# Memory keys and values, the w_glu unit and the new token's maxima moved among the attention heads

**Profile.** The page is one execution under the profiler, slowest core; times in us unless marked ns, Lnnn a source line. Parts: engine busy times, 40 slices in busy tenths (PEclk is TensorE's granted clock), DMA queues, the critical chain, the costliest instruction groups (busy, mean ns, idle before and its releaser), DMA issues. The chain is left out here.

```text
span 988.8 us, 14385 instructions; the slowest of 8 cores (969.1 to 988.8 us)
## 1 busy us (share of the span) xinstructions
PE 902.6 (91%) x5446; PEld 693.1 (70%) x5446; DVE 585.9 (59%) x961; ACT 305.7 (31%) x612; POOL 143.2 (14%) x214
## 2 busy tenths in 40 slices
PE   6989999999998999999988979999999996856897
PEld 6869888798887988888766757666566663335684
DVE  6555275573745647367787735677778853775323
ACT  6442251412314123142242210444444353041200
POOL 1136400000000000000001000221233340033000
PEclk9998999999999999999989989999999997755787
DMA  8435143351432724438174876598589315820211
GB/s 228 171 99 130 55 138 80 99 139 67 129 77 88 140 70 132 70 113 180 33 182 142 84 196 158 116 211 178 127 197 204 87 33 157 253 67 1 64 43 64
DMA packets 113613, 118.75 MB, mean 120 GB/s; under 512 B 66814, under 2 KB 82792, under 8 KB 112010
## 3 DMA queue, kind: packets, MB, share of 16 engines
q1 hardware_dynamic: 109498, 110.38, 45.3%
q10 hardware_dynamic: 2736, 4.29, 1.6%
q0 software_dynamic: 1312, 3.18, 1.4%
HBM read 84.00 MB, written 33.81 MB: 119 GB/s over the span
## 5 line engine op out<-in xcount | busy, mean ns | idle before, releaser
L1275 PE MATMUL banks<-x_hi,w_hi 128*128 128x512 f32 x488 | 196.9, 403 | 7.1 <-DVE x_lo L914 4.7
L1275 PE MATMUL banks<-x_lo,w_hi 128*128 128x512 f32 x488 | 194.4, 398 | 0.0
L1275 PE MATMUL banks<-x_hi,w_lo 128*128 128x512 f32 x488 | 194.2, 398 | 0.0
L1275 PE MATMUL banks<-w_hi,x_hi 128*128 128x390 f32 x256 | 97.5, 381 | 24.3 <-DVE x_lo L914 22.3
L1695 ACT ACTIVATE probs<-banks,negc 128x512 f32<-128x512 f32 (+7 forms) x192 | 86.4, 480 | 100.2 <-PE banks L1765 91.2
L1275 PEld LDWEIGHTS banks<-x_hi,w_hi 128*128 128x128 f32 x488 | 93.0, 191 | 30.8 <-issue 6.3
L1275 PEld LDWEIGHTS banks<-x_hi,w_lo 128*128 128x128 f32 x488 | 92.9, 190 | 22.1
L1275 PEld LDWEIGHTS banks<-x_lo,w_hi 128*128 128x128 f32 x488 | 92.9, 190 | 20.7 <-issue 0.2
L1617 DVE TENSOR_REDUCE part_max<-banks 128x1 f32<-128x512 f32 x120 | 79.9, 685 | 34.0 <-PE banks L1732 16.8
L1275 PE MATMUL banks<-w_hi,x_lo 128*128 128x390 f32 x256 | 90.9, 355 | 0.0
L1275 PE MATMUL banks<-w_lo,x_hi 128*128 128x390 f32 x256 | 90.9, 355 | 0.0
(11 more groups left out here) (372 smaller groups left out, 1422.6 us busy)
## 6 DMA issues: line engine op xcount, KB each, us to landing
x_raw<-in_x_t SPq DMA_DIRECT2D x72, 256.0 KB, 5.2
w_lo_raw<-in_w_in SPq DMA_DIRECT2D x4, 1536.0 KB, 9.8
out_v_all<-v_stage SPq DMA_DIRECT2D x32, 192.0 KB, 3.5
u_ft<-u_stage SPq DMA_DIRECT2D x24, 256.0 KB, 2.0
u_chunks<-u_ft SPq DMA_DIRECT2D x64, 96.0 KB, 4.1
k_one<-khi_t SPq DMA_DIRECT2D x24, 256.0 KB, 5.5
k_hi_lo<-khi_t SPq DMA_DIRECT2D x12, 512.0 KB, 12.5
k_hi_lo<-klo_t SPq DMA_DIRECT2D x12, 512.0 KB, 14.7
```

What stands on the lines that cost most here:

```text
L1275: mm = pe.matmul(dst, lhsT, rhs, start=(k == 0 and ws is whi and xs is xhi), stop=(k == KD - 1 and ws is wlo))
```

**Timings so far.**

| what | before |
|---|---|
| time, median of 3 runs | 1001.06 us (996.73 to 1003.75) |
| the profiled execution's own time | 990.67 us |
| its span (slowest core; all cores 969.1 to 988.8) | 988.8 us |
| TensorE matmuls (PE) busy over the span | 902.6 us, 91% |
| VectorE / ScalarE / GpSimd busy | 585.9 / 305.7 / 143.2 us |
| 800 to 840 us: PE busy, granted clock | 31.50 us, 0.86 |
| 840 to 870 us: PE busy, granted clock, DMA share, rate | 24.81 us, 0.69, 0.84, 249 GB/s |
| 870 to 900 us: PE busy, granted clock, DMA share, rate | 11.59 us, 0.57, 0.05, 18 GB/s |
| 900 to 930 us: PE busy, granted clock | 26.28 us, 0.57 |

**Task.**

```python
def rmsnorm(x, g):
    return x * lax.rsqrt(jnp.mean(x * x, axis=-1, keepdims=True) + RMS_EPS) * g

def memory_kv(mem, g_mem, w_mem_kv):              # mem: 256 tokens x 1024
    kv = jnp.einsum('bnd,de->bne', rmsnorm(mem, g_mem), w_mem_kv)   # 1024 -> 2 * 256
    k, v = jnp.split(kv, 2, axis=-1)
    return split_heads(k, 4), split_heads(v, 4)

def memory_attend(q, k, v):                       # prompt queries over the 256 memory tokens
    p = jax.nn.softmax(jnp.einsum('bqhd,bnhd->bhqn', q, k) * 64 ** -0.5, axis=-1)
    return jnp.einsum('bhqn,bnhd->bqhd', p, v)

def out_projection(x, fox_out, gate_a, ssm_y, gate_s, w_glu, b_glu, mem_out, gate_m, w_out):
    a = fox_out * silu(gate_a)
    s = gelu(ssm_y)
    s = s * sigmoid(s @ w_glu + b_glu) * silu(gate_s)     # the w_glu unit, 384 x 384
    m = mem_out * silu(gate_m)
    return x + concatenate([a, s, m]) @ w_out             # 1024 x 1024
# prompt: 4096 tokens, 6 causal attention heads with forget gates ("fox") of 64 columns,
# an S5 state-space group, the memory attention; then the same for 8 new tokens, which
# attend to 1024 past positions (8 pages of 128 in a paged cache) and to a cached memory.
```

**Modification.** The memory's work becomes a class `Memory`, whose steps are called between tiles of heads 0 to 3: loads in head 0, squares (ScalarE) in head 1, transposes and the first projection in head 2, the second projection and the turned keys in head 3, the stores in head 3. The new token's inputs are loaded in head 4, and its scores and maxima (`NewToken`), with the w_glu unit, run in head 5. The two Gelus move to the last block of `project`, the Sigmoids to the end of the heads. The gathers of the past pages are issued one by one. The product `gated_unit` (VectorE) moves between the steps of the memory attention. The load of `w_out` stays the first transfer of the block behind the heads. Buffers are placed anew.

```diff
                     take(n)
+                    if b == NTB and i == 11:
+                        act.wait_ge(s5.y_out, 3 * NTB)
+                        act.wait_ge(s5.s_out, 2)
+                        fx.gelus(act)
...
     PRE_IN = 28
+    UNIT_TILES = (12, 15, 18)
+    PAGES_TILE, LOG_F_TILE, SCORE_TILES = 13, 21, (14, 16, 18, 20)
+    PAGES_FREE = 5
     busy = range(2 * RUN + 1, 2 * RUN + 3)
...
+                mem.store(sp, o)
+            if h == 4:
+                sp.wait_ge(sc, NT * (h + 1))
+                mem.load_new(nc, sp, a, o)
             store(h)
             if h == 1:
                 sp.wait_ge(c.z_took, NSEG)
                 mx.load_unit(nc, sp, a, c)
         sp.wait_ge(mx.p_in, 32)
+        sp.wait_ge(c.stored["mem"], 32)
 
...
+                i = POOL_TILES.index(kb)
+                if h == 2:
+                    past.gather(pool, a, *(("cache_k", i) if i < PAGES_FREE else ("cache_logf", i - PAGES_FREE)))
+                elif h == 3 and i < PAGES_FREE:
+                    past.gather(pool, a, "cache_logf", NPG - PAGES_FREE + i)
+                elif h == 4:
+                    past.gather(pool, a, *(("cache_k", PAGES_FREE + i) if i < NPG - PAGES_FREE else ("cache_v", i - NPG + PAGES_FREE)))
+                elif h == 5 and i < NPG - PAGES_FREE:
+                    past.gather(pool, a, "cache_v", PAGES_FREE + i)
 
         pool.memset(acc_pool[:, :, 0:q_from(POOL_TILES[0])], 0.0).then_inc(ones_set, 1)
...
                     finish(h - 1)
+                if h == NF - 1 and kb == PAGES_TILE:
+                    new.later_pages(dve)
+                if h == NF - 1 and kb in SCORE_TILES:
+                    new.multiply(dve, SCORE_TILES.index(kb))
+                if h == NF - 1 and kb - 1 in SCORE_TILES:
+                    new.reduce(dve, SCORE_TILES.index(kb - 1))
+                if h == NF - 1 and kb == SCORE_TILES[-1] + 2:
+                    new.new_scores(dve)
+                if h == NF - 1 and kb == SCORE_TILES[-1] + 4:
+                    new.maxima(dve)
         for kb in range(NT - LAGP, NT):
             add(NF - 1, kb)
...
+                    mem.square(act, mem.SQ_TILES.index(kb))
+                if h == mem.TURN_HEAD and kb in mem.COPY_TILES:
+                    mem.copy_turned(act, mem.COPY_TILES.index(kb))
+                if h == mem.TURN_HEAD and kb == mem.FIRST_COPY:
+                    mem.take(act, 0)
+                if h == mem.LAST_HEAD and kb == mem.SECOND_COPY:
+                    mem.take(act, 1)
+                if h == mem.LAST_HEAD and kb == mem.KEYS_COPY:
+                    mem.take_keys(act)
                 if h and kb == RUN:
                     if h == 1:
                         act.wait_ge(c.z_stored[0], 16 * (NSEG // 2))
...
-    fx.scalar = scalar
+        mx.unit_gates(act, c, mem.sig)
+
+    fx.scalar, fx.gelus = scalar, mx.gelus
 
     def first_pass(pe, h, n0, n1):
...
             pe.wait_ge(o_norm, h - 1)
+        if h == mem.TURN_HEAD + 1:
+            pe.wait_ge(mem.copies, mem.XT_AT + 1)
+        if h == mem.LAST_HEAD + 1:
+            pe.wait_ge(mem.copies, mem.KEYS_AT)
         for r in range(QT):
             mm = pe.matmul(c.bank[5][HD:HD + 1, r * P:(r + 1) * P], nm[:, h % 2, r:r + 1], c.ident[:], start=True, stop=True,
...
                             turn_maxima(pe, h + 1)
+                    if h == mem.TURN_HEAD and kb in mem.TURN_TILES:
+                        if kb == mem.TURN_TILES[0]:
+                            pe.wait_ge(o_norm, h)
+                        mem.turn(pe, mem.TURN_TILES.index(kb))
+                    if h == mem.TURN_HEAD and kb in mem.FIRST_TILES:
+                        i = mem.FIRST_TILES.index(kb)
+                        mem.project(pe, 0, 2 * i, 2 * i + 2)
+                    if h == mem.LAST_HEAD and kb in mem.SECOND_TILES:
+                        i = mem.SECOND_TILES.index(kb)
+                        if i == 0:
+                            pe.wait_ge(o_norm, h)
+                        mem.project(pe, 1, 2 * i, 2 * i + 2)
+                    if h == mem.LAST_HEAD and kb == mem.KEYS_TILE:
+                        mem.turn_keys(pe)
+                    if h == NF - 1 and kb in UNIT_TILES:
+                        i = UNIT_TILES.index(kb)
+                        if i == mx.NKS - 1:
+                            pe.wait_ge(o_norm, h)
+                        mx.unit(pe, c, i)
+                    if h == NF - 1 and kb == UNIT_TILES[-1] + 1:
+                        mx.new_unit(pe, c)
+                    if h == NF - 1 and kb == LOG_F_TILE:
+                        new.later_log_f(pe)
                 if h and k0 == RUN:
...
 class Past:
...
-            pool.indirect_dma_start(out=dst[:, n, :], out_offset=None, in_=src,
-                                    in_offset=bass.IndirectOffsetOnAxis(ap=self.rows[:, n:n + 1], axis=0)).then_inc(self.got, 16)
+    def gather(self, pool, a, name, n):
+        dst = {"cache_k": self.k, "cache_v": self.v, "cache_logf": self.lf}[name]
+        src = a[name].rearrange("o n p h d -> (o n p) (h d)") if name != "cache_logf" else a[name].rearrange("o n p h -> (o n p) h")
+        pool.indirect_dma_start(out=dst[:, n, :], out_offset=None, in_=src, in_offset=bass.IndirectOffsetOnAxis(ap=self.rows[:, n:n + 1], axis=0)
+                                ).then_inc(self.got_v if name == "cache_v" else self.got, 16)
 
     def wait(self, pool):
-        pool.wait_ge(self.got, 16 * 3 * NPG)
+        pool.wait_ge(self.got, 16 * 2 * NPG)
+        pool.wait_ge(self.got_v, 16 * NPG)
+
...
+class Memory:
...
+    MT = NMEM // P
+    SQUARES, TURNS = 4, KD // 2
+    SQ_HEAD, TURN_HEAD, LAST_HEAD = 1, 2, 3
+    SQ_TILES = (20, 22, 24, 26)
+    TURN_TILES, COPY_TILES = (13, 15, 17, 19), (14, 16, 18, 20)
+    FIRST_TILES, FIRST_COPY = range(21, 25), 26
+    SECOND_TILES, SECOND_COPY, KEYS_TILE, KEYS_COPY = range(13, 17), 19, 21, 23
+    XT_AT, KV_AT, KEYS_AT = SQUARES + KD, SQUARES + KD + MT, SQUARES + KD + MT + 1
+    NEW_IN = 16 * 12
...
+
+    def load(self, sp, a):
+        sp.dma_start(self.x[:], a["mem_prompt"].rearrange("o (t p) d -> p (o t) d", p=P)).then_inc(self.in_, 16)
+        sp.dma_start(self.w[:], a["w_mem_kv"].rearrange("o (k p) n -> p (o k) n", p=P)).then_inc(self.in_, 16)
+
...
+                sp.dma_start(self.gcol[:, k0:k0 + w // P], z[c0:c0 + w].rearrange("(k p) -> p k", p=P)).then_inc(self.new_in, 16)
+        sp.dma_start(self.mk[:], a["cache_mem_k"].rearrange("(t p) w -> p t w", p=P)).then_inc(self.new_in, 16)
+        sp.dma_start(self.mv[:], a["cache_mem_v"].rearrange("(t p) w -> p t w", p=P)).then_inc(self.new_in, 16)
+        sp.dma_start(self.gate[:], c.gate_t[WF + WS:D].rearrange("(a p) t -> p a t", p=P)).then_inc(self.new_in, 16)
+
+    def store(self, sp, o):
+        sp.wait_ge(self.copies, self.KV_AT)
+        sp.dma_start(o["memk"].rearrange("(t p) w -> p t w", p=P), self.kv[:, :, 0:WM]).then_inc(self.c.stored["mem"], 16)
+        sp.dma_start(o["memv"].rearrange("(t p) w -> p t w", p=P), self.kv[:, :, WM:]).then_inc(self.c.stored["mem"], 16)
+
+    def square(self, act, n):
+
+        t, half = divmod(n, 2)
...
+
+    def turn(self, pe, j):
...
+
+        if j:
+            pe.wait_ge(self.copies, self.SQUARES + 2 * j)
+        else:
+            pe.wait_ge(self.in_, 32)
+        for i in range(2):
+            for t in range(self.MT):
+                k = 2 * j + i
+                tr = pe.transpose(self.c.bank[5][:, (2 * i + t) * P:(2 * i + t + 1) * P], self.x[:, t, k * P:(k + 1) * P], self.c.ident[:])
+        tr.then_inc(self.products, 1)
+
+    def copy_turned(self, act, j):
+
+        act.wait_ge(self.products, j + 1)
+        for i in range(2):
+            k = 2 * j + i
+            act.activation(self.x[:, :, k * P:(k + 1) * P], self.c.bank[5][:, 2 * i * P:2 * (i + 1) * P].rearrange("p (t q) -> p t q", q=P),
+                           ACT.Copy, scale=self.gm[:, k:k + 1]).then_inc(self.copies, 1)
+
+    def project(self, pe, t, k0, k1):
+        if k0 == 0:
+            pe.wait_ge(self.copies, self.XT_AT)
+        for k in range(k0, k1):
+            mm = pe.matmul(self.c.bank[5][:], self.x[:, t, k * P:(k + 1) * P], self.w[:, k, :], start=(k == 0), stop=(k == KD - 1))
+        if k1 == KD:
+            mm.then_inc(self.products, 1)
+
+    def take(self, act, t):
+        act.wait_ge(self.products, self.TURNS + t + 1)
+        act.wait_ge(self.scaled, 3)
+        act.activation(self.kv[:, t, :], self.c.bank[5][:], ACT.Copy, scale=self.rstd[:, t:t + 1]).then_inc(self.copies, 1)
+
+    def turn_keys(self, pe):
+        pe.wait_ge(self.copies, self.KV_AT)
+        for b in range(2):
+            for t in range(self.MT):
+                tr = pe.transpose(self.c.bank[5][:, b * NMEM + t * P:b * NMEM + (t + 1) * P], self.kv[:, t, b * P:(b + 1) * P], self.c.ident[:])
+        tr.then_inc(self.products, 1)
+
...
+class NewToken:
...
+    def multiply(self, dve, j):
+
```

(171 more changed lines are left out.)

221 lines of the change are left out of this document (104 added, 117 removed).

**After the run.** New time over old: 1.013, so slower.

The changed kernel takes 1001.9 us (median of 19 runs, 995.36 to 1068.39), the kernel before 1000.2 us beside it (19 runs). The ratio is 1.013, 95% interval 1.011 to 1.015: about 13 us slower, where 5 us less was forecast. (Runs in which one half of the chip was disturbed are in this and all later medians, and left out of the ratios.)

The account below looks back on a forecast made before the run. It took TensorE to bound the heads and a chain over all engines the block behind them. Sum: -40.7 + 25 + 7 + 3 = about -5 us, giving 996 us, range 982 to 1009 us.

Parts of the forecast that it names:

- The chain of 40.7 us behind the heads goes.: Block behind the heads: nearly all 40.7 us before the memory attention leave, as keys are ready on entry; -40.7 us.
- 27 us of matmuls are added in the heads, 25 of them lost.: Heads, TensorE: 50 matmuls (21.5 us) plus transposes and small products make 27 us; about 1.6 us in 40 idle; +25 us.
- VectorE and ScalarE have room in the heads.: Heads: VectorE and ScalarE have room for the added work; no cost of their own in the sum.
- slower at 1011 us: Heads: added matmuls disturb scores and exponentials, or 3 MB loads delay keys; 40 us for 25; slower by over 1%: 0.13.
- w_out is wanted before it lands, 7 us.: Block behind the heads: w_out lands near 16 us in, ScalarE wants it after 5, delaying second-step exponentials; +7 us.
- 3 us for the gating products.: Memory attention: the unit's gating products, now between VectorE's steps of the attention, cost +3 us.

**Why the prediction was wrong.**

The main cause of the slowdown is where the 3 MB of memory tokens and weights were requested. They were issued in the second half of head 1, 3 us ahead of the next keys. On the slowest core ScalarE, in order, stood 13.2 us for them at a square of the memory tokens, with the exponentials behind it; TensorE stood 12.3 us until 693.05 us and then ran at half clock until 719.7 us. All eight cores had such a pause of TensorE, 7.7 to 12.3 us, and 31 to 38 us of half clock. The loads issued behind the keys, with the squares after them, took the heads from 243.0 to 225.3 us and the kernel from 1.013 to 0.996 of before. That run moved the loads and the squares together and let the squares wait for the tokens alone; with the squares moved alone the kernel was at 1.0035, and TensorE then waited 5.8 us for keys queued behind the same transfers. So it is the burst, with two victims, and not either wait by itself.

The stretches, each a median over the cores, add up so: -40.7 us for the chain, as forecast; +47.0 us in the heads, where 25 were forecast; +15.3 us in the memory attention, where 10 were; and -5.9 us in the output product, which had no term.

Point by point:

- *The chain of 40.7 us behind the heads goes.* Right: from the last reciprocal of the heads to the memory attention's first scores it was 46.7 us before and 6.0 after.
- *27 us of matmuls are added in the heads, 25 of them lost.* Right for what it priced. With the loads behind the keys the heads are 27 to 29 us longer than before (225.3, and 223.2 with the split of `w_out` moved too, against 196.0), with some 4 us of half clock in head 5 on part of the cores among them. So the heads had little slack for it: head 3, with half of the projection and no disturbance, went from 34.0 to 39.4 us. The Trainium skill, Perfetto Trace Analysis, section Identifying the Most-Contended Engine, warns that matmul busy time is a poor measure of how close TensorE is to its limit, because matmuls are pipelined. Here the busy figure before, 38.4 of 40 us, was not misleading.
- *VectorE and ScalarE have room in the heads.* This is the step that failed. ScalarE had room in busy time (17.5 of 40 us), but what was put into its order carried a wait for a transfer. A share of busy time does not say what an engine's next instruction waits for. The heads lost 47.0 us and not 25; some 18 of the 22 missed came back with the loads and the squares moved. The prediction named the 3 MB of loads, as a reason why it might end slower at 1011 us, but only through the keys, and gave it a small chance. That victim turned up only once the other was taken away.
- *w_out is wanted before it lands, 7 us.* The mechanism was right, the size a little low: the wait was 11.35 us on the slowest core. With the first split of `w_out` a step later the memory attention fell from 63.9 to 55.9 us, so at least 8 us hung on it; ScalarE still waited 4.6 to 8.8 us at the later place.
- *3 us for the gating products.* Not settled: with the first split a step later the attention was still 6.5 to 8.1 us longer than the 48.6 before. The six gating products took 4.1 us of VectorE in the changed kernel. The products of VectorE that run beside GpSimd are no reason for the growth: all sixteen took 15.4 us before and 15.2 us after. How much falls to the gating, and how much to a `w_out` that still lands late, was not tried apart.
- *Not in the sum:* the output product got shorter by 5.9 us. In the profiled execution before, four of the eight cores had a granted clock of 0.81 for 58 us or more of it and took 69 to 70 us, the others 61 to 62; after, none had. Against the four cores at full clock only 1.3 us are left, so this row hides part of the miss by luck. Why the clock was lower on the four is open.

**What to carry to other kernels.**

Before work is moved into a stretch that is "bound by another engine", go through each wait that it brings and ask when its transfer is really issued: the queue's own timeline, not the loop index, says so. A prefetch goes behind the transfers that the critical engine wants next, and its first reader gets a semaphore of its own and a place well after the landing. A pause can be paid twice, once as standstill and again in clock: here pauses of TensorE of 8 to 12 us came with 31 to 38 us of half clock, and heads 1 and 2 together took 100 us in place of 80 with the loads behind the keys.

**What the runs showed of the hardware.**

- After the pause the clock stayed at half long after TensorE was busy again: on the slowest core it stopped at 680.7 us, the clock fell to half at 682.2 us, TensorE resumed at 693.05 us, was busy 20.00 us of the 20 from 700 us, and got its full clock at 719.7 us, 26.7 us after it resumed; on the other cores this took 27 to 30 us. That TensorE runs at 1.2 GHz when idle and that activity releases it is what the Trainium skill, TensorE: Matmul & The Clock Gate, Part 1, states. The trace agrees with the fall.
- The clock also fell without such a pause: on core 6 of the run with the loads behind the keys it was at half for 24 us from 675.5 us, with no pause of TensorE over 1 us, and head 1 took 43.9 us in place of 34.8. Why is open.
- A third level beside half and full showed in the profiled execution before: 0.81 in 930 to 960 us on cores 2 to 5, with 115 or 116 matmuls in the 30 us against 130 or 131 on the others at 1.00.
- Keys behind a large transfer on the same queue came late: with the squares moved alone, `k_one`, issued at 688.65 us, 2.5 us behind the 2 MB of `mem_w`, was awaited until 702.34 us, 13.7 us after its issue, where the median of its landings in that run was 6.0 us. `mem_w` itself landed at 700.9 us, and a small `mix_t` issued behind it at 699.4 us. The Trainium skill, DMA: Bandwidth & Descriptors, section Two DMAs through the same engine are not ordered, says that within one queue of an engine descriptors start in order, though they need not finish so. These landings fit both.
- The 4 MB of `w_out` took 16.3 us from the first issue to the first use that waited for it (876.15 to 892.42 us), 258 GB/s on that core.
- Four products of VectorE (`mem_p` times `mem_rtot`) took 1.14 us alone (881.31 us) and 7.02 us (896.56 us) while GpSimd worked on `wo_lo`, whose four products took 9.60 us. The Trainium skill, Advanced Engine Details and Errata, section Mode Summary, notes that VectorE's second SBUF port is shared with GpSimd, and that GpSimd's instructions and those of VectorE that use both ports block each other. The two durations fit this; that these products use both ports is not shown.
